# First MLP's way down: half of the inner tiles by seven products of half blocks, and tile work spread over the rounds

### What is the reference?

```python
def squared_relu_mlp(h, w1, w2):
    return jnp.square(jax.nn.relu(h @ w1)) @ w2
...
    for layer in range(DEPTH):
...
        x = x + squared_relu_mlp(rms_norm(x, ffn_norm[layer]), w_ffn_in[layer], w_ffn_out[layer])
    return rms_norm(x, final_norm)
```

### What was edited?

1. **The way down** takes output tiles in pairs (a, b). Of the 8 inner tiles of a block the first four are two pairs that go by the seven products (6 matmuls each). The other four stay plain: S11, S12, S21, S22, 12 matmuls each. That makes 90 matmuls for two output tiles, in the order M1, M5, M2, M6, M3, S11, M7, S12, M4, S22, S21. Results go from PSUM straight to quarters of `X` in eight additions or subtractions of DVE (`down_add`), with waits of PE for them (`down_read`).
2. **The hidden tiles 0 to 3** need differences and sums of halves (`diff_tile`, `sum_tiles`), each with a high part from ACT and a low part from DVE.
3. **Weights** of the way down come as six items for two output tiles (`DOWN_ITEMS`), in the half slots of the way up. DVE makes an item's low part one step behind ACT's cast.
4. **The norm's factor**: the tiles of `X` are divided by it before block 0's results come in (`scale_pair`, 16 multiplications of 320 columns; its rows come from five more transposes of PE and two copies of ACT), and every tile is multiplied by it once at the end (`next_tile`), in place of the 32 multiplications of results (640 columns each).
5. The tile work of ACT is cut up and spread over the rounds of a pair (`keep_tile`, `square_tile`, `tile_hi`).
6. Four semaphores of tables become one, `tables_landed`, which all their readers await.

```diff
+MIXED = 2
+DOWN = ("M1", "M5", "M2", "M6", "M3", "S11", "M7", "S12", "M4", "S22", "S21")
+DOWN_ITEMS = (("M1", "M5"), ("M2", "M6"), ("M3", "M7"), ("S1",), ("M4",), ("S2",))
+DOWN_AHEAD = {1: 0, 3: 1, 6: 2, 7: 3, 8: 4, 10: 5}
+READS = 8
...
         @block.tensor
...
+                    down(fb, i, "M1", 0, True, [hidden_left(2 * m) for m in first_pairs], mixed_tile(0))
...
+                    down(fb, i, "M5", 2, True, [hidden_right(2 * m) for m in first_pairs])
...
+                    down(fb, i, "M2", 1, True, [hidden_left(2 * m + 1) for m in first_pairs], mixed_tile(1))
+                    pe.wait_ge(down_read, READS * pair + 1)
+                    down(fb, i, "M6", 0, False, [hidden_sum(0, m) for m in first_pairs], sums(0))
+                    pe.wait_ge(down_read, READS * pair + 2)
+                    down(fb, i, "M3", 2, False, [hidden_right(2 * m + 1) for m in first_pairs])
+                    down(fb, i, "S11", 1, False, [hidden_left(k) for k in plain], plain_tile)
+                    pe.wait_ge(down_read, READS * pair + 3)
+                    down(fb, i, "M7", 0, False, [hidden_sum(1, m) for m in first_pairs], sums(1))
+                    down(fb, i, "S12", 2, False, [hidden_right(k) for k in plain])
+                    pe.wait_ge(down_read, READS * pair + 5)
+                    down(fb, i, "M4", 0, False, [hidden_sum(2, m) for m in first_pairs], sums(2))
...
+                    down(fb, i, "S22", 3, True, [hidden_right(k) for k in plain])
+                    down(fb, i, "S21", 0, False, [hidden_left(k) for k in plain])
...
+                    if fb == 0 and (j, name) == (3, "M1"):
+                        pe.wait_ge(r_ready, 2)
+                        spread(0, sd_tok[:, 0:WB]).then_inc(spread_done, 1)
+                way_down(fb)
...
         @block.scalar
...
                     if name == "M6":
+                        if j >= 2:
+                            act.wait_ge(h_sum_ready, mixed + 2)
                         act.copy(c1[j % 2][:, HW:WIN], up_ps(j, 0)).then_inc(u_kept, 1)
...
                     if name == "M3" and last:
+                        keep_tile(fb, KT - 2)
+                        square_tile(fb, KT - 2)
                         tile_hi(fb, KT - 2)
...
+                keep_tile(fb, KT - 1)
+                square_tile(fb, KT - 1)
                 tile_hi(fb, KT - 1)
...
         @block.vector
...
+            def down_add(fb, i, n, k, half, bank, sign, done):
+
+                at = READS * (PAIRS_FB * fb + i)
+                dve.wait_ge(up_done, down_step(fb, i, DOWN.index(done)) + 1)
+                if n >= 2:
+                    dve.wait_ge(down_read, at + {2: 0, 3: 1, 4: 2, 5: 3, 6: 5, 7: 0}[n])
+                dve.tensor_tensor(quarter(k, half), quarter(k, half), down_ps(i, bank), sign).then_inc(down_read, 1)
...
+                for i in range(PAIRS_FB):
+                    a, b = 2 * i, 2 * i + 1
+                    x = down_item(fb, i + 1, 0)
+                    final = fb == FB - 1
+                    down_add(fb, i, 0, a, 0, 0, ALU.subtract, "M1")
+                    if i == 0:
+                        tile_lo(fb, KT - 2)
+                    else:
+                        split_item(x - 1)
+                    if x < ITEMS * FB:
+                        first_sum(x)
+                    down_add(fb, i, 1, b, 1, 2, ALU.subtract, "M5")
+                    if i == 0:
+                        tile_lo(fb, KT - 1)
+                        split_item(x - 2)
+                        split_item(x - 1)
+                    if final and i:
+                        next_low(2 * i - 2)
+                    if x < ITEMS * FB:
+                        split_item(x)
+                    down_add(fb, i, 2, a, 1, 0, ALU.subtract, "M6")
+                    if x < ITEMS * FB:
+                        split_item(x + 1)
+                    if final and i:
+                        next_low(2 * i - 1)
+                    down_add(fb, i, 3, a, 0, 1, ALU.add, "S11")
+                    down_add(fb, i, 4, b, 1, 0, ALU.add, "M7")
...
```

More of the change, by code:

```diff
@@ L136, in link, with in_mlp0, places @@
         self.eng.wait_ge(self.sem, self.k)
-def is_up(u):
-    return U_MLP0 <= u < U_K1 and (u - U_MLP0) // KT % 2 == 0
+def in_mlp0(u):
+    return U_MLP0 <= u < U_K1
 def whole(n):
-    return sum(not is_up(u) for u in range(n))
-def places(first, more, skip_up=False):
-    free, made, taken, products = [(i, None, N_UNITS) for i in range(first)], first, [], []
+    return sum(not in_mlp0(u) for u in range(n))
+def places(first, more, skip=False):
+    free, made, taken, items = [(i, None, N_UNITS) for i in range(first)], first, [], []
     for u in range(N_UNITS):
[L154 to L159, removed]
+        if skip and in_mlp0(u):
+            if u == U_MLP0:
+                slots = [(-1, 2 * place + half, before) for place, before, _ in free for half in (0, 1)]
+                for x in range(ITEMS * FB):
+                    _, slot, before = slots.pop(0)
+                    items.append((slot, before))
+                    slots = sorted(slots + [(last_step(x), slot, ("step", last_step(x)))], key=lambda of: of[0])
+                ends = sorted((max(step for step, slot, _ in slots if slot // 2 == place), place) for place in range(first))
+                free = [(place, ("step", step), N_UNITS) for step, place in ends]
             taken.append((None, None))
@@ L695, in summed, with hidden_left, hidden_right, hidden_sum @@
                 return T_hi[:, i, m, :], T_lo[:, i, m, :]
+            def hidden_left(k):
+                return A_hi[:, k, 0:HW], A_lo[:, k, 0:HW]
+            def hidden_right(k):
+                return A_hi[:, k, HW:WIN], A_lo[:, k, HW:WIN]
+            def hidden_sum(n, m):
+                return TH_hi[:, n, m, :], TH_lo[:, n, m, :]
+            def down(fb, i, name, bank, start, tiles, ready=None):
+                n = DOWN_STEP_ITEM[name]
+                pe.wait_ge(up_ready, down_item(fb, i, n) + 1)
+                for m, of in enumerate(tiles):
+                    if ready is not None and i == 0:
+                        pe.wait_ge(*ready(m))
+                    hi, lo = of
+                    for p, (w, b) in enumerate(((0, hi), (0, lo), (1, hi))):
+                        last = pe.matmul(down_ps(i, bank), down_w(fb, i, name, w)[:, P * m:P * (m + 1)], b,
+                                         start=start and m == 0 and p == 0, stop=(m == len(tiles) - 1 and p == 2),
+                                         skip_group_check=True)
+                last.then_inc(up_done, 1)
@@ L1655, in _, with scale_pair @@
+            def scale_pair(i):
+                dve.wait_ge(scale_kept, 2)
+                for k in (2 * i, 2 * i + 1):
+                    for half in (0, 1):
+                        last = dve.tensor_tensor(quarter(k, half), quarter(k, half), scale_rows[half], ALU.mult)
+                link(last)
             for fb in range(FB):
```

495 lines of the change are left out of this document (358 added, 137 removed).

### What does the profiler show before the change?

The page is one execution under the profiler, slowest core; times in us unless marked ns, Lnnn a source line. Parts: engine busy times, 40 slices in busy tenths (PEclk is TensorE's granted clock), DMA queues, the critical chain, the costliest instruction groups (busy, mean ns, idle before and its releaser), DMA issues.

```text
span 962.1 us, 14920 instructions; the slowest of 8 cores (961.0 to 962.1 us)
## 1 busy us (share of the span) xinstructions
PE 952.8 (99%) x6096; PEld 904.9 (94%) x6096; DVE 625.5 (65%) x899; ACT 470.1 (49%) x771; POOL 15.8 (2%) x33
## 2 busy tenths in 40 slices
PE   9999999999999999999999999999999999999997
PEld 7799999999999999999999999999988899978885
DVE  5775676766787536764467446766653276689886
ACT  5612333344467512671158313762333455589985
POOL 0000000010000000000000000000000010000000
PEclk9999999999999999999999999999999999999999
DMA  8521111142122421232123321232164255199994
GB/s 258 180 66 44 46 65 54 57 142 101 66 67 67 132 77 34 88 110 89 45 66 109 111 66 44 89 110 84 49 190 149 65 155 188 51 313 307 343 316 178
DMA packets 32516, 114.74 MB, mean 119 GB/s; under 512 B 3920, under 2 KB 5072, under 8 KB 32320
## 3 DMA queue, kind: packets, MB, share of 16 engines
q1 hardware_dynamic: 29808, 103.30, 33.6%
q0 software_dynamic: 2496, 10.47, 3.6%
q10 hardware_dynamic: 144, 0.02, 0.0%
HBM read 113.25 MB, written 0.52 MB: 118 GB/s over the span
## 4 chain that ended last, share of the span: by engine, by line
PE 95%; DMA 1%; SPq 1%; ACT 1%; DVE 1%; issue 0%; ACTq 0%
PE PS L513 42%; PE PS L683 20%; PE PS L526 19%; PE PS L801 5%; PE PS L518 2%; DMA M<-x_in 1%; PE PS L871 1%; PE PS L858 1%; PE PS L568 1%; PE PS L843 1%; SPq L460 0%; PE PS L595 0%; PE PS L592 0%; PE PS L581 0%; PE PS L551 0%; PE PS L845 0%
## 5 line engine op out<-in xcount | busy, mean ns | idle before, releaser
L995 ACT CAST W_hi<-raw 128x1024 fp32r<-128x1024 f32 x83 | 86.7, 1046 | 137.4 <-PE PS L513 109.6
L513 PE MATMUL PS<-A_hi,W_hi 128*128 128x320 f32 x640 | 146.0, 309 | 0.0
L513 PE MATMUL PS<-A_lo,W_hi 128*128 128x320 f32 x640 | 145.8, 309 | 0.0
L513 PE MATMUL PS<-A_hi,W_lo 128*128 128x320 f32 x640 | 145.7, 309 | 0.0
L1345 DVE TENSOR_TENSOR W_lo<-raw,W_hi 128x1024 fp32r<-128x1024 f32 x83 | 101.3, 1220 | 28.9 <-ACT W_hi L995 27.7
L513 PEld LDWEIGHTS PS<-A_lo,W_hi 128*128 128x128 f32 x640 | 107.1, 188 | 0.0
L513 PEld LDWEIGHTS PS<-A_hi,W_lo 128*128 128x128 f32 x640 | 107.0, 188 | 0.0
L513 PEld LDWEIGHTS PS<-A_hi,W_hi 128*128 128x128 f32 x640 | 106.9, 188 | 0.0
L1694 DVE TENSOR_TENSOR M<-PS,R 128x640 f32<-128x640 f32 x32 | 26.4, 825 | 97.2 <-PE PS L513 97.2
L683 PE MATMUL PS<-G_lo,W_hi 128*128 128x320 f32 x256 | 79.0, 309 | 0.0
L683 PE MATMUL PS<-G_hi,W_lo 128*128 128x320 f32 x256 | 78.9, 308 | 0.0
(11 more groups left out here) (297 smaller groups left out, 2010.8 us busy)
## 6 DMA issues: line engine op xcount, KB each, us to landing
raw<-weights SPq DMA_DIRECT2D x129, 512.0 KB, 3.6
X<-weights SPq DMA_DIRECT2D x24, 512.0 KB, 12.4
in_g<-weights SPq DMA_DIRECT2D x16, 512.0 KB, 12.1
spare<-weights SPq DMA_DIRECT2D x9, 512.0 KB, 12.0
M<-weights SPq DMA_DIRECT2D x9, 512.0 KB, 12.3
M<-bias_in POOLq DMA_DIRECT2D x13, 320.0 KB, 9.4
X<-x_in SPq DMA_DIRECT2D x8, 320.0 KB, 9.3
X<-x_in POOLq DMA_DIRECT2D x8, 320.0 KB, 9.3
```

The source lines that it names most:

```text
L513: last = pe.matmul(PS[:, pair_of(c) + half, 0:width], w[:, P * k:P * (k + 1)], x[:, k, first + width * half:first + width * (half + 1)], s ...
L995: act.copy(w_part(u, 0), landed_at(u)).then_inc(w_hi, 1)
```

### How fast was the old version?

| | us |
|---|---|
| median of 3 runs | 964.74 (964.70 to 965.45) |
| profiled execution, its own time | 963.9 |
| its span, slowest core | 962.1 (all cores 961.0 to 962.1) |
| PE busy | 952.8, 99% of the span, 6096 matmuls and transposes |
| weight loads, DVE, ACT, POOL busy | 904.9, 625.5, 470.1, 15.8 |
| granted clock of TensorE | 0.998 to 0.999 of full |

### What did the forecast say?

PE was taken to bound the kernel, almost never waiting. -14.08 + 0.55 + 2.2 (A) + 12.8 (B) + 2.8 (C) = +4.3 us on the profiled 963.9 gives 968.2, median 0.84 above: 969.0 us; range 959 to 974.

### Did it help?

Slower: a run takes 0.71% more time than it did.

| | before | after |
|---|---|---|
| median, us | 964.76 | **972.06** |
| ratio, 95% interval | 1 | 1.0071 (1.0057 to 1.0084) |
| profiled execution; its span | 963.9; 962.1 | 971.36; 969.2 |
| PE busy, instructions | 952.8, 6096 | 944.7, 6005 |
| DVE, ACT busy | 625.5, 470.1 | 713.0, 505.4 |

What follows compares the result with a forecast made beforehand.

Steps and rivals of the forecast that it cites:

- The net work: On PE, 96 matmuls fewer (-14.08 us) and five transposes more (0.55 us): 13.5 us less if nothing waits.
- Place B: From way up to way down, each block: PE waits for DVE's readings at M3 and M7, 3.2 us, 12.8 in all.
- The walk's marks: Times at Place B from S, the way down's due start: S + 0.55, S + 5.69 and S + 9.35.
- Place C: Block 3's way down, pairs 1 and 2: added norm work on DVE delays readings, so PE waits 2.8 us.
- Place A: Way up, third pair: PE's M7 waits 0.73 us for ACT's copy of M6, three times, 2.2 us.
- The transposes: Block 0's way up, third pair: five transposes already there cover most of Place A's 0.73 us wait.
- `scale_pair(0)`: Block 0, from way up to way down: its 1.6 us on DVE stand behind tile 7 and change nothing.
- Rival 4: PE's waits drop the clock to 1.2 GHz for one pair per block: 10.8 us each, +47, 1012 us; chance 0.04.
- Pairs 1 to 3: no wait: Way down, blocks 0 to 2: DVE has 8.2 us of work in a 13.2 us pair, so PE never waits.
- rival 3: DVE instructions hold their full length: B 18.0, A 3.9, C 5, so +13.4, 978 us; chance 0.06.

Runs made afterwards that it cites:

- e5: e4 with pair 0's fourth and fifth readings ahead of the next pair's weight items, and `scale_pair(0)` two rounds earlier: 958.08 us, ratio 0.9937.
- e1: The changed kernel with the third PSUM reading ahead of hidden tile 7's low part in pair 0 of each way down: 967.77 us, ratio 1.0040.
- e4: The changed kernel with the moves of e1, e2 and e3, plus pair 0's second reading ahead of tile 6's low part: 961.21 us, ratio 0.9969.
- e3: The changed kernel with the next norm's DVE work behind the readings PE awaits in block 3's way down: 969.14 us, ratio 1.0054.
- e2: The changed kernel with the second hidden sum's low part five DVE instructions earlier in each way up: 967.28 us, ratio 1.0035.
- e6: e5 with nine small idle DVE instructions ahead of tile 7's low part in pair 0, blocks 1 to 3: 967.14 us, ratio 1.0032.

### Why the prediction came out as it did

The forecast was 969.0 and slower; measured were 972.06 and slower, inside the range. Step by step:

- **The net work, -13.5.** Shown by e5: once the waits are added up, nothing else is left.
- **Place B, 3.2 a block.** Measured 3.05 in block 1. The walk's marks were S + 0.55, S + 5.69 and S + 9.35 for M3's reading, tile 7's high part and the third reading; the trace has S + 0.55, 5.45 and 9.11. Starts of instructions, not lengths, were the right measure. e1 and e4 show its cause.
- **Place C, 2.8.** Measured 2.8, at the four products named. Shown by e3.
- **Place A, 0.73 three times: too small.** Measured 1.15 three times. Two terms were off, on core 5:

```profile
407.56 0.48 DVE L1934 TENSOR_TENSOR TH_lo<-spare,TH_hi 128x320 fp32r<-128x320 f32 x1
408.25 0.49 DVE L1905 TENSOR_TENSOR spare<-M 128x320 f32<-128x320 f32 x1 [0.20 <-DVE TH_lo L1934]
...
409.66 0.68 DVE L1821 TENSOR_TENSOR raw<-raw 128x512 f32<-128x512 f32 x1
410.38 0.69 DVE L1821 TENSOR_TENSOR raw<-spare,raw 128x512 f32<-128x512 f32 x1
410.99 0.48 DVE L1934 TENSOR_TENSOR TH_lo<-M,TH_hi 128x320 fp32r<-128x320 f32 x1
```
```profile
411.59 0.43 ACT L1334 COPY M<-PS 128x320 f32<-128x320 f32 x1 [1.98 <-DVE TH_lo L1934]
```

  I gave L1905, which has to wait for the L1934 before it, a start 0.48 us later; the trace has 0.69. And ACT's copy starts 0.12 after DVE's end where I had 0.05. PE's restart adds 0.1, which no term had.
- **Block 0: two misses.** The transposes cover A but for 0.33 (and 0.26). And `scale_pair(0)`, priced at nothing because it "stands behind tile 7", stands ahead of the first reading: M6 waits 1.21 for it (e4). The block's four waits cost 3.9 us (0.33, 1.21, 0.33, 1.03 and 0.26 for each), 0.7 more than the 3.2 of the sum.
- **The clock: not in the sum.** Rival 4 had a fall for a whole pair in each block at 10.8 us. It came in small: 1.6 us in one block on four cores, and the slowest core is one of them. The mechanism was named as a rival, at 47 us and a chance of 0.04; the forecast held no term for it.
- **"Pairs 1 to 3: no wait"** holds for the changed kernel, but not behind other orders: in e5 block 0's pair 1 waits 0.72.

In numbers, against a forecast of +4.3: waits on an undisturbed core cost 19.4 in place of 17.8 (+1.6: A 1.2 and block 0 0.7 more, B 0.2 and C 0.1 less), the clock 1.6 more. That gives +7.5 for core 7's MLP, whose rows give 431.09 - 423.45 = +7.6; the median rose by 7.3.

On when DVE's next instruction starts, the Trainium skill (VectorE: DVE Perf Modes, The DRAIN you can't avoid) says that the next op does not start until the pipe empties, and goes on that an op that is not held starts earlier. The prediction built rival 3 on the first of these sentences alone. The trace agrees with the second: behind a 320 an instruction that awaits nothing of DVE's own starts 0.40 later, 0.08 ahead of the 320's recorded end (428.08 to 428.48). Where DVE awaits its own last instruction, the start comes behind the recorded end, by 0.03 at L1821 (31 times in the MLP on core 5), and by 0.20 at L1905 in all four blocks. L1905 awaits four semaphores and L1821 one; that this makes the difference was not tested.

### What carries over to other kernels?

When PE's work shrinks, list for every product which reading of PSUM it waits for and what stands ahead of that reading in the reader's queue. Here the order of the same work on DVE and ACT was worth 14.4 us (ratios 1.0071 and 0.9922, each to the kernel before on its own chip), about as much as the 13.5 of the algorithm. Then look again after each move, since a wait hides the next one: more than half of what e1 took away came back two products later. Fixed bundles such as `scale_pair` are best cut and put where the queue shows idle time.

### What did the hardware show?

- One wait of PE of 2.33 us let the granted clock fall from 2.4 to 1.2 GHz on some cores and not on others, in 17 of 24 places; two of 1.04 and 1.33 in 0 of 24. The changed kernel's 0.88 with 1.70 or 1.79 brought it on in 4 of 24, and the same two waits in 3 of 24 in e2 and in e3. All ten of these falls lie in block 2, the one block whose second wait is 1.79. The waits of block 0 (1.21, 0.33, 1.02) brought it on one to three cores in e1 (there with 0.35 for the third), e2 and e3, and on none in the changed kernel. Why one core falls and its neighbour with the same waits does not stays open.
- A fall made the MLP 1.3 to 1.9 us longer in blocks 1 to 3, and 0.6 to 0.9 in block 0 (e3, e1), where the core that fell no longer waited at M7 or M4. The slowest of 8 cores is often one that has a fall.
- The Trainium skill (TensorE: Matmul & The Clock Gate, HAM oscillation) tells of a kernel whose pauses bring the clock down in round after round. e6's core 7, with a fall in each of three blocks, is that in small.
- A wait of PE between matmuls of 320 columns costs 0.26 us more than the idle time that its row shows, as the sums of nine kernels bear out within 0.2 us.
